# x1 and the norm rows fetched in seven pieces, two w_mod tiles on TensorE, and the last V blocks in another order, in a conditioned hybrid layer with product-key experts

## The diff under test

Tiles 1 and 3 of w_mod are multiplied by TensorE from their ring slots, in 32 one-column products that sum both tiles; ScalarE copies the sums to `modc`, adding 1 to the scale, and VectorE adds to them the columns of the six tiles it still does. The ring slots of tiles 1 and 3 are freed by TensorE's last product. x1 comes back as four transfers at V blocks 64, 68, 72 and 76, gate2 at 80, the norm rows at 84 and 88. The last four V blocks, which all lie in the ring, are multiplied for the first dense block of tokens and then for the second, with a semaphore after each.

```diff
+        BY_TENSOR = (1, 3)
+        MV_ = MT - len(BY_TENSOR)
+        def vector_tiles(i):
+            return sum(m not in BY_TENSOR for m in range(i + 1))
...
             def load_mod(i):
                 k, col = mod_tile(i)
-                if i >= 4:
-                    sp.wait_ge(s_mu, i - 3)
+                if i - 4 in BY_TENSOR:
+                    sp.wait_ge(s_mup, 1)
+                elif i >= 4:
+                    sp.wait_ge(s_mu, vector_tiles(i - 4))
...
-                if i == NKEYS + 64:
-                    sp.dma_start(x1r[:, :, :], x1_d.rearrange("b p d -> p b d")).then_inc(s_tail, 16)
+                for b in range(NB):
+                    if i == NKEYS + 64 + 4 * b:
+                        sp.dma_start(x1r[:, b, :], x1_d[b]).then_inc(s_tail, 16)
+                if i == NKEYS + 80:
                     sp.dma_start(gate2r, gate2_d).then_inc(s_tail, 16)
+                if i == NKEYS + 84:
                     sp.dma_start(ln2g, ln2_g.partition_broadcast(P)).then_inc(s_tail, 16)
+                if i == NKEYS + 88:
                     sp.dma_start(ln2b, ln2_b.partition_broadcast(P)).then_inc(s_tail, 16)
...
 # ScalarE
+            act.wait_ge(s_mup, 1)
+            for part in range(2):
+                lo, hi = KC * part // 2, KC * (part + 1) // 2
+                copy(modc[:, lo:hi], bank[7 - part][:, lo:hi])
+                nc.scalar.activation(modc[:, KC + lo:KC + hi], bank[7 - part][:, KC + lo:KC + hi],
+                                     ACT.Identity, bias=1.0).then_inc(s_mcp, 1)
             for k in range(KC):
                 act.wait_ge(s_xt, k + 1)
                 copy(hT[:, :, k, :], split(bank[4 + k % 2])).then_inc(s_xte, 1)
             for part in range(2):
                 lo, hi = KC * part // 2, KC * (part + 1) // 2
-                act.wait_ge(s_mc, part + 1)
-                copy(modc[:, lo:hi], bank[7 - part][:, lo:hi])
-                nc.scalar.activation(modc[:, KC + lo:KC + hi], bank[7 - part][:, KC + lo:KC + hi],
-                                     ACT.Identity, bias=1.0).then_inc(s_mce, 1)
                 act.drain()
+                act.wait_ge(s_mce, part + 1)
...
 # VectorE
             for i in range(MT):
+                if i in BY_TENSOR:
+                    continue
...
+                if i == KC - 1:
+                    dve.wait_ge(s_mcp, 2)
+                    for side in range(2):
+                        lo, hi = KC * side // 2, KC * (side + 1) // 2
+                        dve.wait_ge(s_mc, side + 1)
+                        cols = modc[:, :].rearrange("p (a k) -> p a k", a=2)[:, :, lo:hi]
+                        rest_of = bank[7 - side][:, 2 * KC:4 * KC].rearrange("p (a k) -> p a k", a=2)[:, :, lo:hi]
+                        nc.vector.tensor_tensor(cols, cols, rest_of, ALU.add).then_inc(s_mce, 1)
...
-            dve.wait_ge(s_blk, 2 * NKEYS)
+            dve.wait_ge(s_yd, 1)
             normalise2(2, pa[:, :])
             finish(1)
+            dve.wait_ge(s_yd, 2)
             normalise2(3, pb[:, :])
...
 # TensorE
+            pe.wait_ge(s_col, 1)
+            for i in BY_TENSOR:
+                pe.wait_ge(s_m[i % 4], 16 * (i // 4 + 1))
+            for j in range(2 * KC):
+                for i in BY_TENSOR:
+                    mm = nc.tensor.matmul(bank[7 - j % KC * 2 // KC][:, j:j + 1], m_ring[:, i % 4, j * P:(j + 1) * P],
+                                          siluc[:, mod_tile(i)[0]:mod_tile(i)[0] + 1], start=i == BY_TENSOR[0],
+                                          stop=i == BY_TENSOR[-1])
+            mm.then_inc(s_mup, 1)
             pe.wait_ge(s_x, 16)
...
+            def weigh_block(i, tb):
+                for half in range(2):
+                    mm = nc.tensor.matmul((pa, pb)[tb][:, 512 * half:512 * (half + 1)],
+                                          dense[:, i, tb * P:(tb + 1) * P],
+                                          stream[i % RS][:, 512 * half:512 * (half + 1)],
+                                          start=i == 0, stop=i == NKEYS - 1)
+                return mm
             for i in range(NKEYS):
                 m = NKEYS + i
                 pe.wait_ge(s_s[m % RS], 16 * (m // RS + 1))
...
-                mm.then_inc(s_blk, 1)
+                mm = weigh_block(i, 0)
+                if i < NKEYS - RS:
+                    weigh_block(i, 1).then_inc(s_blk, 1)
+            mm.then_inc(s_yd, 1)
+            for i in range(NKEYS - RS, NKEYS):
+                mm = weigh_block(i, 1)
+            mm.then_inc(s_yd, 1)
```

More of the change, by code:

```diff
@@ L232, in build @@
         s_mu = sem("w_mod_tile_used")
+        s_mup = sem("w_mod_tiles_used_by_tensor")
+        s_mcp = sem("mod_columns_of_tensor_copied")
         s_mc = sem("mod_columns_in_psum")
@@ L280, in build @@
         s_blk = sem("expert_block_used")
+        s_yd = sem("dense_result_in_psum")
         s_act = sem("dense_gelu_ready")
@@ L436, in _ @@
                 if n == 9:
-                    sp.wait_ge(s_mu, MT)
+                    sp.wait_ge(s_mu, MV_)
                     sp.dma_start(wout[:, :, :], w_out.rearrange("(k p) n -> p k n", p=P)).then_inc(s_wo, 16)
@@ L1200, in _ @@
             group(NF, 0, LAG % TOPK)
-            dve.wait_ge(s_tail, 64)
+            dve.wait_ge(s_tail, 16 * (NB + 3))
             normalise2(0, yf[:, 0, :])
@@ L1227, in _ @@
                 mm.then_inc(s_xt, 1)
-            pe.wait_ge(s_mu, KC)
+            pe.wait_ge(s_mu, vector_tiles(KC - 1))
             for part in range(2):
@@ L1231, in _ @@
                     for j in (k, KC + k):
-                        mm = nc.tensor.matmul(bank[7 - part][:, j:j + 1], mod_cols[:, j * P:(j + 1) * P],
+                        mm = nc.tensor.matmul(bank[7 - part][:, 2 * KC + j:2 * KC + j + 1], mod_cols[:, j * P:(j + 1) * P],
                                               ones[:, 0:1], start=True, stop=True)
@@ L1236, in mod_rows @@
             def mod_rows(steps):
-                pe.wait_ge(s_mu, MT)
+                pe.wait_ge(s_mu, MV_)
                 for j in steps:
```

## What the kernel has to compute

```python
mod = jax.nn.silu(c) @ w_mod + b_mod                     # w_mod (1024, 6144)
shift1, scale1, gate1, shift2, scale2, gate2 = split(mod, 6)
h = x * (1.0 + scale1) + shift1
proj = h @ w_in
...
x = _layernorm(alpha * x + (1.0 + gate1) * y_mix, ln1_g, ln1_b)
h2 = x * (1.0 + scale2) + shift2
y_ffn = _peer(h2, peer_wq, peer_subkeys, peer_u, peer_v)  # top 16 experts, 8 heads
x = _layernorm(alpha * x + (1.0 + gate2) * y_ffn, ln2_g, ln2_b)

def _peer(...):
    ...                                                   # scores, top_k, softmax
    u = peer_u[ib]
    a = gelu(einsum('thkd,td->thk', u, tb))
    vv = peer_v[ib]
    return einsum('thk,thkd->td', gb * a, vv)
```

## The kernel as it stood

| | before |
|---|---|
| median of 3 runs | 1563.95 us (1558.27 to 1567.44) |
| profiled execution | 1563.18 us, span 1561.1 us |
| TensorE busy | 1384.8 us (89%) |
| VectorE busy | 1194.6 us (77%) |
| GpSimd busy | 671.8 us (43%) |
| mean transfer rate | 304 GB/s over the span |
| chain that ended last | VectorE 40%, DMA 25%, TensorE 18% |

### Profiler output for the unedited kernel

One profiled execution on the slowest core, in us unless ns is written; L12 is line 12 of the kernel. 1 busy time (PEld: TensorE's weight loads), 2 busy tenths in 40 slices (PEclk: granted clock), 3 DMA queues, 4 the chain that ended last, 5 costly groups with the idle time before them and its releaser, 6 DMA issues.

```text
span 1561.1 us, 16266 instructions
## 1 busy us (share of the span) xinstructions
PE 1384.8 (89%) x5099; PEld 909.2 (58%) x5099; DVE 1194.6 (77%) x2476; ACT 280.5 (18%) x618; POOL 671.8 (43%) x578
## 2 busy tenths in 40 slices
PE   2999999989999999999999847789999969999900
PEld 2474677555478888888888736654444424444400
DVE  4640365767999999999989899996767667686688
ACT  2313001012112121212121248830000000000001
POOL 1003301235864454545555530037566545656560
PEclk8899999999999999999999979999999989999955
DMA  9954111459899999999999950049999999999982
GB/s 348 409 187 162 55 41 47 156 204 368 312 318 409 359 399 364 384 358 401 387 401 389 409 209 1 1 184 409 409 409 409 406 410 407 406 403 406 398 301 116
DMA packets 138923, 474.12 MB, mean 304 GB/s; under 512 B 15019, under 2 KB 30933, under 8 KB 134741
## 3 DMA queue, kind: packets, MB, share of 16 engines
q0 software_dynamic: 75648, 274.24, 45.8%
q1 hardware_dynamic: 59334, 194.65, 32.4%
q10 hardware_dynamic: 3856, 4.19, 0.7%
HBM read 464.64 MB, written 8.39 MB: 303 GB/s over the span
## 4 chain that ended last, share of the span: by engine, by line
DVE 40%; DMA 25%; PE 18%; issue 7%; DVEq 6%; POOL 4%; ACT 0%; POOLq 0%; ACTq 0%
DMA rings<-in_peer_v,idx 21%; DVE yf L1100 12%; PE pa L1275 7%; DVE rings L1076 5%; DVE temps L1127 4%; POOL rings L501 3%; DVEq L1031 3%; DMA rings<-in_peer_u,idx 3%; PE pb L1399 3%; DVE big L1138 2%; PE pb L1275 2%; DVE big L829 1%; DVE temps L1000 1%; DVE temps L1003 1%; DVE temps L1041 1%
## 5 line engine op out<-in xcount | busy, mean ns | idle before, releaser
L501 POOL DMA_INDIRECT rings<-in_peer_v,idx x256 | 290.2, 1134 | 484.7 <-DVE yf L1100 442.6
L501 POOL DMA_INDIRECT rings<-in_peer_u,idx x256 | 310.6, 1213 | 232.5 <-DVE idx L1011 100.0
L1100 DVE SCALAR_TENSOR_TENSOR yf<-rings,temps,yf 128x1024 f32<-128x1024 f32 x254 | 326.1, 1284 | 80.5 <-DMA rings<-in_peer_v,idx 76.0
L1076 DVE CUSTOM_DVE_ANT_0 rings<-rings,h2f 128x1024 f32<-128x1024 f32 x256 | 323.4, 1266 | 81.0 <-DMA rings<-in_peer_u,idx 80.5
L1568 PE MATMUL pa<-rings,big 128*128 128x512 f32 x256 | 121.9, 599 | 14.0 <-DMA rings<-in_peer_v 13.2
L1568 PE MATMUL pb<-rings,big 128*128 128x512 f32 x256 | 120.3, 592 | 0.0
L1568 PE MATMUL pa<-hT,big 128*128 128x512 f32 x256 | 120.3, 592 | 0.0
L1568 PE MATMUL pb<-hT,big 128*128 128x512 f32 x256 | 120.3, 592 | 0.0
L1275 PE MATMUL pa<-hT,big 128*128 128x256 f32 (+2 forms) x368 | 117.9, 478 | 0.0
L1540 PE MATMUL pc<-hT,rings 128*128 128x256 f32 x512 | 113.1, 379 | 0.0
L1540 PE MATMUL pb<-hT 128*128 128x256 f32 x512 | 113.1, 379 | 0.0
(11 more groups left out here) (227 smaller groups left out, 1645.3 us busy)
## 6 DMA issues: line engine op xcount, KB each, us to landing
rings<-in_peer_ut SPq DMA_DIRECT2D x64, 512.0 KB, 6.8
hT<-in_peer_ut SPq DMA_DIRECT2D x64, 512.0 KB, 6.9
rings<-in_peer_v SPq DMA_DIRECT2D x64, 512.0 KB, 6.7
hT<-in_peer_v SPq DMA_DIRECT2D x64, 512.0 KB, 6.7
big<-in_w_mod SPq DMA_DIRECT2D x24, 1024.0 KB, 9.6
big<-in_w_in SPq DMA_DIRECT2D x12, 1024.0 KB, 5.7
big<-in_wq_tiles SPq DMA_DIRECT2D x8, 1024.0 KB, 6.4
big<-in_w_out SPq DMA_DIRECT2D x1, 4096.0 KB, 16.5
```

What stands on the lines that cost most here:

```text
L501: pool.indirect_dma_start(ring, None, table[:, :], bass.IndirectOffsetOnAxis(ap=idx_col, axis=0)).then_inc(landed, 16)
L1076: nc.vector.tensor_tensor_reduce(out=u, in0=u, in1=h2f[:, n % 2, :], scale=1.0, scalar=0.0, op0=ALU.mult, op1=ALU.add, accum_out=dots[:, n ...
L1100: nc.vector.scalar_tensor_tensor(out=y, in0=v, scalar=coef, in1=y, op0=ALU.mult, op1=ALU.add).then_inc(s_vu, 1)
```

## On the chip

The edit cost 0.65% of the run time.

| | before | after |
|---|---|---|
| median of 6 runs each | 1563.86 us (1558.27 to 1567.44) | 1572.10 us (1569.98 to 1576.36) |
| ratio | | 1.0065, 95% interval 1.0050 to 1.0081 |
| profiled execution, span | 1561.1 us | 1570.0 us |
| TensorE busy | 1384.8 us | 1400.5 us |
| VectorE busy | 1194.6 us | 1189.0 us |

The kernel became slower, by 8 us between the medians and 10 us by the ratio. VectorE has less to do, as intended, and the end comes later.

What follows compares the result with a forecast made beforehand. VectorE's w_mod passes, then the transfers, were taken to bound the front, and transfers the dense stage. Front -1.5, gather-only end +1 and block order 0 gave -0.5 us: 1562 us, range 1553 to 1569 us.

Steps and rivals of the forecast that it cites:

- the price of a one-column product: Front, w_mod tiles on TensorE: 64 instructions at full clock, 0.11 to 0.14 us each, done near 21 us.
- The other side: Front: products at half clock, 0.22 us each, slots freed near 27.5 us, front +5 us, about 1569 us; slower given 0.07.
- The stall in the V stream: Dense stage: seven pieces remove nearly all of about 13 us, returned as a longer gather-only end, +1 us.
- The price of the gathers alone: End of V stage: ten rows, 5.3 MB, left behind; at 266 and 367 GB/s alone, about 14 us.
- The order of the last blocks: Last V blocks: one sum finishes some 7 us sooner, but VectorE reads it 50 us after TensorE stops: 0.

## Looking back

### Why the prediction was wrong, and where it was right

The forecast was 1562 us, within 0.5% of the kernel before, with 1569 us as the upper bound and as the strongest way to the slower side. Measured were 1572.1 us, 0.65% slower (0.50 to 0.81%).

**The main cause.** The two w_mod tiles on TensorE hold their ring slots until 28.46 us, since the 64 one-column instructions take 13.80 us. The transfers stand still from 22 to 28 us, VectorE's last pass of the front ends 7.2 us later (42.16 us instead of 35.01), and all that follows is behind. With this part alone in the kernel before, the time is 1.0058 of the one before (1.0039 to 1.0078); with one tile instead of two in that same kernel, whose 32 instructions are over at 17.55 us, while SyncE is still issuing the transfer into the slot that VectorE's first pass freed at 17.44, it is 1.0000 (0.9989 to 1.0011). Making the same 64 instructions faster by work put ahead of them (11.28 us for 13.80) freed the slots at 27.06 us, ended the last pass 2.5 us earlier than in the full change and brought its ratio from 1.0065 to 1.0038 (1.0021 to 1.0055, which just meets the 1.0050 to 1.0081 of the full change). The three together show the cause; they also show that it takes both tiles to do harm. The turns of x, which TensorE does behind these products and so later too, are over at 34.5 us, ahead of the last pass, and hold nothing up.

**The step that failed: the price of a one-column product.** The forecast took 0.11 to 0.14 us for each instruction, "at the full clock seen before 30 us", and so put the last one near 21 us. The price at full clock was not far off: 22 of them ran at 0.100 us each in the run with work ahead. What failed was the reading of the clock. The profile's PEclk column stood at 1.00 from the start of the kernel, also where TensorE had not yet done anything. It had no record there: the first record of the granted clock in the trace is a rise, at 23.5 us in the kernel before and at 31.4 us in the kernel after. The weight loads of the turns of x tell the real pace. In the kernel before, weight loads as the timeline of TensorE's loads shows them (start us, us for all, then their number):

```profile
22.34 1.42 PEld L1225 LDWEIGHTS pc<-ident,big 128*128 128x128 f32 x8 [0.24 <-ACT hT L588]
24.14 0.96 PEld L1225 LDWEIGHTS pc<-ident,big 128*128 128x128 f32 x8 [0.39 <-ACT hT L588]
25.49 0.42 PEld L1225 LDWEIGHTS pc<-ident,big 128*128 128x128 f32 x4 [0.39 <-ACT hT L588]
```

and in the kernel after:

```profile
28.10 1.76 PEld L1265 LDWEIGHTS pc<-ident,big 128*128 128x128 f32 x8
...
31.89 0.42 PEld L1265 LDWEIGHTS pc<-ident,big 128*128 128x128 f32 x4 [0.34 <-ACT hT L605]
```

At 28.10 us, behind 13.8 us of one-column products and with PEclk at 1.00, eight loads take 1.76 us, 0.22 each; from 31.89 us four take 0.42 us, 0.105 each. The engine had been at half clock (1.2 GHz) all the time before, and rose only with the 128-column turns. The same could be read in the kernel before, between 22.34 and 25.49 us. The Trainium skill, "TensorE: Matmul & The Clock Gate", section "What's actually happening", says that the throttled state is the default and that activity releases it. By that rule the products at the start run at 1.2 GHz, and the trace agrees: 0.216 us each there, and 0.218 (6.99 / 32) where the half clock is on record. But not every activity released it here: 13.80 us of one-column products did not, and the 128-column turns behind them did.

**The other side was the right mechanism, sized too small.** The forecast named it: the half clock, 64 instructions in 14 us, slots free near 27.5 us, the front 5 us longer, 1569 us. The 14 us came out as 13.80. The start was 14.66 us, since tile 3 lands later than reckoned, so the slots came free at 28.46; from there three tiles had to be issued and landed, 11.3 us, plus the last pass. That made 7.2 us of front instead of 5. It was given too little weight: 0.07 to all that is slower by over 0.5%, although the price at half clock was the only one with a row for just this kind of instruction behind it.

**The stall in the V stream: right.** It was forecast that the seven pieces would remove 13 us of idle time of TensorE and that the gathers would give it back, +1 us on balance. With the fetches and the block order alone the stage of TensorE is 13.0 us shorter, from 454.1 to 441.1 us between its first and last product, and the kernel takes 1.0013 of the time before (0.9999 to 1.0028), about 2 us more. VectorE's last U row comes 2.5 us later from the start of that stage. The price of the gathers alone was a choice, though: 5.3 MB at the 367 GB/s of one of the forecast's two rows are 14 us, at the mean of both rows, 317 GB/s, nearly 17, so +1 us could have been +4 from the same rows. The transfers run at 409 GB/s as long as the stream does, with the stall or without; the bytes are the same; behind the stream the gathers alone move 363 and 311 GB/s. A stall of an engine under a saturated set of transfers was no loss to be won back. The two pairs of medians that hold this part against the same kernel without it put it at 0.1% (1.0065 against 1.0058) and 0.3% (one tile, 1.0029 against 1.0000), so its size is known only to within some 4 us.

**The order of the last blocks: right by the trace, not run alone.** TensorE's last product for the first dense block starts at 1471.6 us and the last for the second at 1478.5, 6.9 us apart as forecast, and VectorE starts its last gathered row only at 1539 us.

**What stays open.** The front is 7.2 us late and the whole kernel 8 to 10. Between them the lag isn't constant: in the profiled execution it is 10.3 us at the first block of the U stream, 7.1 us where TensorE starts on V, 8.8 us at the last U row. Part of the first rise is a stretch in which the attention part of the kernel ran at half clock, which the windows show after and not before:

```profile
195.00:202.00 7.00, 7.00 (x20) 4.69 (x20) 1.88 (x3) 2.51 (x3) 0.00 (x0) 0.52 0.00 0
```

With the w_mod tiles alone the granted clock has no such stretch at that place, and its lag at the U stream is 7.3 us, while the whole was as late. So it is no part of the main cause. Nor does it come with the w_mod part: with the fetches and the block order alone, whose front ends only 0.4 us later than before, such a stretch lies a little earlier, at a granted clock of 0.50 from 190 to 195 us.

Why the kernel with one tile and the seven pieces had a median 4 us above the one before, though its front is 0.4 to 1.4 us shorter in two profiled executions, wasn't settled. From TensorE's first product on V to VectorE's last V row the three kernels that fetch in one go took 501.0 to 503.0 us and the five profiled executions with seven pieces 502.5 to 504.2 us, so a us or so of it may lie there; the rest is open.

### What to carry to other kernels

Price a new instruction by a row of the same kind in the same clock, and check the clock of a stretch by the durations in it before relying on the column: a 1.00 ahead of the engine's first work is no measurement. When work on a ring's tile moves to another engine, what counts is when that engine frees the slot: if it isn't before the next transfer could start, the ring stands still until then, and with transfers issued in order the slots behind it wait as well. An engine's idle time while the transfers are full is worth nothing by itself; reckon what the same bytes will do at the end, where fewer transfers are in flight.

### What the runs showed of the hardware that was not expected

- A float32 product of 128 x 128 weights by one column, recorded as two instructions, took 0.216 us for each of them at half clock and 0.100 us at full clock.
- 13.8 us of nothing but such products did not bring the clock up: the weight loads right behind them still took 0.22 us. And in the run with 18 products of 128 columns ahead of them, the clock rose at 14.6 us, still under those, and fell at 18.0 us while one-column products ran without a pause. TensorE counted as busy in the profile all this time (10.00 us of 10).
- The PEclk column reads 1.00 ahead of the first change on record (23.5 us in the kernel before, 31.4 us in the kernel after); in the run just named, 12 instructions in 2.00 us and 15 in 1.70 us stood one after the other under the same 1.00.
